# Weight rows of 4 KB and half-split down chunks for the narrow expert items

### What does this kernel compute?

```python
gu = x_blk @ w_gate_up[e] + b_gate_up[e]
g = jnp.minimum(gu[:, :D_EXPERT], SWIGLU_LIMIT)
u = jnp.clip(gu[:, D_EXPERT:], -SWIGLU_LIMIT, SWIGLU_LIMIT)
act = (u + 1.0) * (g * jax.nn.sigmoid(SWIGLU_ALPHA * g))
return act @ w_down[e] + b_down[e]
```

### What was edited?

For items below 128 columns a weight transfer takes half of the rows, whole rows of 1024 columns (4 KB), in place of 512 columns (2 KB) of all rows. All four gate chunks then come before the four up chunks, and the first two down chunks are unsplit and the last two split. Two transfers that together hold the gates (or ups, or downs) start together, once their whole pair has been used. A class of 120 columns is added between 128 and 112. Wider items keep rows of 2 KB, and the loads for the item after the last wide one change over. In the staging buffers, three of 32 KB replace six of 16 KB.

```diff
-WIDTHS = (256, 192, 184, 176, 168, 160, 152, 144, 136, 128, 112, 96)
+WIDTHS = (256, 192, 184, 176, 168, 160, 152, 144, 136, 128, 120, 112, 96)
-HALVES = 128
+SLIM = 128
...
+def rows_of(a, e, q):
+
+    r = slice(q % 2 * D // 2, (q % 2 + 1) * D // 2)
+    if q < 4:
+        src = a.w_gate_up[0][bass.ds(e, 1), r, q // 2 * D:(q // 2 + 1) * D]
+    else:
+        src = a.w_down[0][bass.ds(e, 1), r, :]
+    return src.rearrange("o (k p) n -> p (o k) n", p=P)
+
+
+def by_columns(w_st, q):
+    return w_st[q // 2][:, :, q % 2 * D // 2:(q % 2 + 1) * D // 2]
+
+
+def by_rows(w_st, q):
+    return w_st[q // 2][:, q % 2 * KT // 2:(q % 2 + 1) * KT // 2, :]
+
+
+IN_TURN = (0, 2, 1, 3)
...
+        def staged_sy(eng, c, n, w):
+            if long(w):
+                for h in range(2):
+                    eng.wait_ge(w_in[2 * (c // NP) + h], 16 * n)
+            else:
+                eng.wait_ge(w_in[slot(c)], 16 * n)
...
+        def long(w):
+            return fast and w < SLIM
+
+        def split_down(w):
+            if not fast:
+                return ()
+            return range(NP) if w > SLIM else range(NP // 2, NP) if long(w) else range(NP // 2)
...
+        def chunk_of(c, w):
+
+            if long(w):
+                return c < NP, c % NP
+            return c % 2 == 0, c // 2
...
+            def load(e, q, by_row=False):
+                to, src = (by_rows(w_st, q), rows_of(a, e, q)) if by_row else (by_columns(w_st, q), columns_of(a, e, q))
+                sp.dma_start(to, src).then_inc(w_in[q], 16)
...
+                def load_up(i, e_next, by_row):
+                    if not by_row:
+                        sp.wait_ge(lo_s, NG * i + 7)
+                        load(e_next, 2)
+                    sp.wait_ge(lo_s, NG * i + 8)
+                    for q in range(2 if by_row else 3, 4):
+                        load(e_next, q, by_row)
+
+                def load_later(i, by_row):
+                    e_later = expert(sp, i + 2)
+                    if not by_row:
+                        sp.wait_ge(lo_s, NG * i + NG + 3)
+                        load(e_later, 0)
+                    sp.wait_ge(lo_s, NG * i + NG + 4)
+                    for q in range(0 if by_row else 1, 2):
+                        load(e_later, q, by_row)
...
+                    def behind(lo, hi, down_free, per_item):
+                        with sp.If(hi > lo):
+                            with sp.Fori(lo, hi) as i:
+                                e_next = expert(sp, i + 1)
+                                load_up(i, e_next, True)
+                                load_later(i, True)
+                                sp.wait_ge(down_free, per_item * i + per_item)
+                                for q in range(4, 6):
+                                    load(e_next, q, True)
+                            sp.nop()
...
+                    behind(ends[1], ends[2], down_lo_s, NP)
+                    behind(ends[2], n_items - 1, down_free_s, 1)
```

More of the change, by code:

```diff
@@ L1372, in stage_d @@
         eid_s, eid_mm, items_s = sem("eid_s"), sem("eid_mm"), sem("items_s")
+        ends_step = sem("ends_step")
         zeroed = sem("zeroed")
@@ L1389, in _ @@
             pool.wait_ge(zeroed, 1)
+            step = Chain(pool, ends_step)
+            pool.wait_ge(items_s, 1)
+            wide = upto[0:1, WIDTHS.index(SLIM), E_ - 1:E_]
+            for k in range(3):
+                step(pool.tensor_scalar(ends_f[:, k:k + 1], wide, float(k - 2), 0.0, ALU.add, ALU.max))
+            step(pool.tensor_scalar(ends_f[:, 3:4], upto[0:1, NV - 1, E_ - 1:E_], -1.0, None, ALU.add))
+            step(pool.tensor_scalar(ends_f[:, 0:3], ends_f[:, 0:3], ends_f[0:1, 3:4], None, ALU.min))
+            step(pool.tensor_copy(m.ends[:], ends_f[:, 0:3]))
         @block.scalar
@@ L1470, in _ @@
             dve.tensor_copy(m.bounds[:], upto[0:1, :, E_ - 1])
-            last_wide = WIDTHS.index(HALVES)
-            dve.scalar_tensor_tensor(out=m.n_wide[:], in0=upto[0:1, NV - 1, E_ - 1:E_], scalar=-1.0,
-                                     in1=upto[0:1, last_wide, E_ - 1:E_], op0=ALU.add, op1=ALU.min)
             dve.wait_ge(row_mm, 1)
@@ L1522, with columns_of @@
 FIRST_SLOTS = 2
-def weights_of(a, e, q):
+def columns_of(a, e, q):
     n = 512
@@ L1553, in slot, with place @@
         return (c // 4) * 2 + c % 2 if c < NG else 4 + (c - NG) // 2
-    def part(c):
-        return (c // 2) % 2 if c < NG else c % 2
+    def place(c):
+        return IN_TURN[c % NP] if c < NG else c - NG
     with ExitStack() as ctx:
@@ L1562, in sem @@
             return ctx.enter_context(nc.semaphore(tag + "_" + name))
-        w_st = m.w_st if fast else [at(f"w_st{i}", [P, KT, 2 * CW], F32, 16 * KIB * i) for i in range(NSLOT)]
+        w_st = m.w_st if fast else [at(f"w_st{i}", [P, KT, D], F32, 32 * KIB * i) for i in range(NSLOT // 2)]
         o = 16 * NSLOT
@@ L1586, in stage_e @@
                     for q, n in enumerate(("gate", "up")))
+        gate_slim = [at(f"gate_slim{i}", [P, 2, P], F32, (176 + i) * KIB) for i in range(NP)]
         bias = at("bias", [P, 24], F32, 202 * KIB)
@@ L1599, in stage_e @@
                               for n in ("p_g", "p_u", "p_d", "p_t"))
+        p_gu = p_g + p_u
         w_in = m.w_in if fast else [sem(f"w_in{i}") for i in range(NSLOT)]
@@ L1630, in stage_e, with gate_of, columns, gate_at @@
         p_gate = p_d[0][:, :, 0:SLOTB]
[L1632 to L1636, removed]
+        def long(w):
[4 more added lines that the diff above has]
+            return range(NP) if w > SLIM else range(NP // 2, NP) if long(w) else range(NP // 2)
+        def gate_of(j, w):
+            return (gate_slim[j] if long(w) else gate[j % 2])[:, :, 0:w]
+        def columns(j, w):
+            return IN_TURN[j] if long(w) else j
+        def chunk_of(c, w):
+            if long(w):
+                return c < NP, c % NP
+            return c % 2 == 0, c // 2
+        def gate_at(j, w):
+            return j if long(w) else 2 * j
+        def up_at(j, w):
+            return NP + j if long(w) else 2 * j + 1
+        def bank_of(c, w):
+            return p_gu[c % NP] if long(w) else (p_g if c % 2 == 0 else p_u)[c // 2 % 2]
         def parts_of(w):
-            return (a_hi, a_lo) if w > HALVES else (a_slim_hi, a_slim_lo)
-        def ring(c, w):
-            return c % RING if halves(w) else c % RI
+            return (a_hi, a_lo) if w > SLIM else (a_slim_hi, a_slim_lo)
+        def ring(c):
+            return c % RING
         EARLY = 2
@@ L1713, in run, with load_down, among_wide @@
+                def load_down(i, e_next, half):
+                    sp.wait_ge(down_lo_s, NP * i + 2 * half + 2)
+                    load(e_next, 4 + half)
                 if fast:
+                    ends = [sp.value_load(m.ends[0:1, k:k + 1], min_val=0, max_val=ITEMS - 1) for k in range(3)]
                     e1 = expert(sp, 1)
[L1716 to L1719, removed]
+                    with sp.If(ends[1] > 0):
+                        sp.wait_ge(lo_s, 3)
+                        load(e1, 0)
+                        sp.wait_ge(lo_s, 4)
+                        load(e1, 1)
+                        sp.nop()
+                    with sp.If(ends[1] < 1):
+                        sp.wait_ge(lo_s, 4)
+                        for q in range(2):
+                            load(e1, q, True)
+                        sp.nop()
+                    def among_wide(lo, hi, by_row):
+                        with sp.If(hi > lo):
+                            with sp.Fori(lo, hi) as i:
+                                e_next = expert(sp, i + 1)
+                                load_up(i, e_next, False)
+                                load_down(i, e_next, 0)
+                                load_later(i, by_row)
+                                load_down(i, e_next, 1)
+                            sp.nop()
+                    def behind(lo, hi, down_free, per_item):
+                        with sp.If(hi > lo):
+                            with sp.Fori(lo, hi) as i:
+                                e_next = expert(sp, i + 1)
+                                load_up(i, e_next, True)
[3 more added lines that the diff above has]
+                                    load(e_next, q, True)
+                            sp.nop()
+                    with sp.If(ends[0] > 0):
+                        with sp.Fori(0, ends[0]) as i:
+                            e_next = expert(sp, i + 1)
+                            load_up(i, e_next, False)
+                            load_down(i, e_next, 0)
+                            load_later(i, False)
+                            load_down(i, e_next, 1)
+                        sp.nop()
+                    among_wide(ends[0], ends[1], True)
+                    behind(ends[1], ends[2], down_lo_s, NP)
+                    behind(ends[2], n_items - 1, down_free_s, 1)
@@ L1723, in run @@
                         load(e0, q)
[L1725 to L1736, removed]
```

(155 more changed lines are left out.)

10 lines of the change are left out of this document (5 added, 5 removed).

### What does the profiler show before the change?

One profiled execution on the slowest core, in us unless ns is written; L12 is line 12 of the kernel. 1 busy time (PEld: TensorE's weight loads), 2 busy tenths in 40 slices (PEclk: granted clock), 3 DMA queues, 4 the chain that ended last, 5 costly groups with the idle time before them and its releaser, 6 DMA issues.

```text
span 1880.5 us, 53844 instructions
## 1 busy us (share of the span) xinstructions
PE 1800.9 (96%) x21814; PEld 1650.7 (88%) x21814; DVE 1402.1 (75%) x2678; ACT 1231.7 (65%) x1649; POOL 411.4 (22%) x304
## 2 busy tenths in 40 slices
PE   8999998998987999999999999999999999999996
PEld 7777765666876999999999999999999999999996
DVE  5553637775258888888888899999889877757755
ACT  6565327873114777777777788877777776656654
POOL 4000000001003212111112332333122224434433
PEclk9999999999988999999999999999999999999998
DMA  5211101004438988889999999999999999999994
GB/s 153 56 44 39 30 24 45 2 1 142 142 120 295 369 293 308 304 302 320 325 320 322 328 313 343 344 336 345 373 375 365 372 372 374 377 375 372 362 370 134
DMA packets 251408, 479.07 MB, mean 255 GB/s; under 512 B 17312, under 2 KB 38096, under 8 KB 251264
## 3 DMA queue, kind: packets, MB, share of 16 engines
q1 hardware_dynamic: 231040, 443.59, 64.9%
q0 software_dynamic: 20256, 33.94, 7.6%
HBM read 466.96 MB, written 47.19 MB: 273 GB/s over the span
## 4 chain that ended last, share of the span: by engine, by line
PE 50%; issue 6%; DVE 6%; ACT 4%; DMA 2%; DVEq 0%; SPq 0%; POOLq 0%; ACTq 0%; POOL 0%
PE E_p_d L2254 9%; PE E_p_g L2242 5%; PE E_p_g L2245 5%; PE E_p_g L2244 5%; PE E_p_u L2242 5%; PE E_p_u L2245 5%; PE E_p_u L2244 5%; PE E_p_d L2242 3%; PE E_p_d L2245 3%; PE E_p_d L2244 3%; DVE E_w_lo L1996 3%; DMA E_w_st<-in_w_down 2%; PE E_p_t L2180 2%; PE E_p_t L2195 2%; ACT E_w_hi L1869 2%
## 5 line engine op out<-in xcount | busy, mean ns | idle before, releaser
L1996 DVE SCALAR_TENSOR_TENSOR E_w_lo<-E_w_st,E_w_hi 128x2048 f16<-128x2048 f32 x336 | 767.2, 2283 | 31.7 <-ACT E_w_hi L1869 30.5
L1869 ACT ACTIVATE E_w_hi<-E_w_st 128x2048 f16<-128x2048 f32 x336 | 639.0, 1907 | 20.3 <-PEq L1325 16.8
L2242 PE MATMUL E_p_u<-E_x_hi,E_w_hi 128*128 128x128 f16 (+9 forms) x2048 | 366.9, 222 | 1.5 <-DVE E_w_lo L1996 1.4
L2244 PE MATMUL E_p_g<-E_x_lo,E_w_hi 128*128 128x128 f16 (+9 forms) x2048 | 366.9, 222 | 0.5 <-issue 0.5
L2242 PE MATMUL E_p_g<-E_x_hi,E_w_hi 128*128 128x128 f16 (+9 forms) x2048 | 366.9, 222 | 0.0
L2245 PE MATMUL E_p_g<-E_x_hi,E_w_lo 128*128 128x128 f16 (+9 forms) x2048 | 366.9, 222 | 0.0
L2245 PE MATMUL E_p_u<-E_x_hi,E_w_lo 128*128 128x128 f16 (+9 forms) x2048 | 366.8, 222 | 0.0
L2244 PE MATMUL E_p_u<-E_x_lo,E_w_hi 128*128 128x128 f16 (+9 forms) x2048 | 366.8, 222 | 0.0
L1799 POOL DMA_INDIRECT out<-E_y_rows,E_idx_out x66 | 152.6, 2312 | 488.0 <-ACT E_y_rows L1887 467.1
L2242 PE MATMUL E_p_d<-E_a_hi,E_w_hi 128*128 128x160 f16 (+6 forms) x1024 | 210.6, 231 | 6.9 <-DVE E_a_lo L2090 3.5
L2245 PE MATMUL E_p_d<-E_a_hi,E_w_lo 128*128 128x160 f16 (+6 forms) x1024 | 210.5, 231 | 0.0
(11 more groups left out here) (419 smaller groups left out, 3487.2 us busy)
## 6 DMA issues: line engine op xcount, KB each, us to landing
E_w_st<-in_w_gate_up SPq DMA_DIRECT2D x130, 2048.0 KB, 13.5
E_w_st<-in_w_down SPq DMA_DIRECT2D x64, 2048.0 KB, 18.7
A_w_st<-in_w_in SPq DMA_DIRECT2D x20, 512.0 KB, 4.0
A_x_rows<-in_x SPq DMA_DIRECT2D x8, 512.0 KB, 7.9
C_x_res<-in_x SPq DMA_DIRECT2D x8, 512.0 KB, 4.7
x_rows<-C_x SPq DMA_DIRECT2D x8, 512.0 KB, 5.2
out<-C_x SPq DMA_DIRECT2D x8, 512.0 KB, 5.9
h_rows<-C_h SPq DMA_DIRECT2D x8, 512.0 KB, 4.5
```

The costliest lines, as they stand in the source:

```text
L1869: act.activation(w_hi[r][:], staged(c), ACT.Copy, scale=SW).then_inc(hi_s if c < NG else down_hi_s, 1)
L1996: dve.scalar_tensor_tensor(out=w_lo[r][:], in0=staged(c), scalar=SW, in1=w_hi[r][:], op0=ALU.mult, op1=ALU.subtract, accum_out=total[:, c: ...
L2242: pe.matmul(o_, wh, hi[:, k, 0:w], start=h == 0 and k == 0, stop=False, skip_group_check=True)
L2244: pe.matmul(o_, wh, lo[:, k, 0:w], start=False, stop=False, skip_group_check=True)
```

### How long did it take before?

| | |
|---|---|
| median of 3 runs | 1878.76 us (1878.45 to 1881.33) |
| the profiled execution: time, span | 1882.29 us, 1880.5 us |
| TensorE, its weight load | 1800.9 us (96%), 1650.7 us (88%) |
| VectorE, ScalarE, GpSimd | 1402.1 us (75%), 1231.7 us (65%), 411.4 us (22%) |
| DMA | 479.07 MB, mean 255 GB/s |
| items at 128 columns; at 112 and 96 | 1290 to 1513 us; 1513 to 1864.5 us |

### What was predicted before the run?

It took TensorE and the DMA to bind items below 128 columns together. Gains of 24 us (TensorE) and 4 (new class), less 9 (stalls on low parts), made 19 us: 1860 us, range 1846 to 1876.

### What happened to the run time?

Change in run time: +7.4%.

The changed kernel takes 2020.33 us (median of four runs, 2015.49 to 2021.97) against 1878.61 us before: a ratio of 1.0744, 95% interval 1.0727 to 1.0761, or 142 us slower. The profiled execution took 2021.97 us, with a span of 2020.2 us.

A forecast was written before the change was run, and what follows sets the result against it.

The forecast's parts named there:

- the coarser loading would be covered: Weight loading in pairs: staging frees in coarser steps, but split-chunk buffers and slack before the next gates should cover it; no loss counted.
- the sum: Whole kernel: 24 us from lighter TensorE work, plus 4, less 9 for stalls, makes 19 us gained.
- The strongest way to the other side: Thin items: 4 KB rows no faster, full VectorE delays chunks, loads wait about 1 us per item; about 1890 us; slower 0.09.
- TensorE's saving: Items below 128 columns: two of four down chunks become split, saving about 2.4 us per item, 24 us for ten.
- the class of 120 columns: New class takes up to six items from the 128-column class; guess of three, gaining 1 to 2 us each.
- Transfers in rows of 4 KB are faster: Thin items' DMA: 400 GB/s in place of 376, so an item's traffic takes 33.2 us in place of 35.
- a third of the gain: Thin items: VectorE near 32.3 us of an expected 33.5, so likely stalls on low parts; 9 us taken off.

### Why was the prediction wrong?

I forecast 1860 us, faster; the kernel took 2020.33, slower by 142 us. Point by point:

- **What failed: that the coarser loading would be covered.** I wrote that loading in pairs frees the staging in coarser steps and that the ring (the buffers of split chunks) and the slack before the next gates should cover it, so that the sum has no term for it. I didn't walk through the queue's program against the new moment of the splits. The single queue issues in program order: the next item's ups, the later item's gates, the next item's downs. It waits to issue the gates until all gates of the next item have been split. Before, the splits that it waited for, of the next item's first four chunks, came ahead of the down results. In the changed kernel they come after the two down splits and between the down results, so the downs of the next item are issued only after the downs of this one have landed and been used, and they stand behind 4 MB of gates: 25 us of transfer plus 21 us of work, one after the other, 46.4 us per narrow item against 35.5 before.
- **The main cause, shown:** the down transfers went out late and behind the later item's gates. With them moved ahead of the gates in the queue's program (the order mended), and nothing else changed, the kernel took 1867.8 us, 152.5 less. With the down transfers ahead but issued no earlier than the gates were, it took 1932.96 us, so the place in the queue and the moment of issue both count, 87 and 65 us. The queue of the changed kernel stood for up to 28.8 us at a wait for VectorE's low parts, with the down issues behind it. The page DMA: Bandwidth & Descriptors of the Trainium skill states in Anatomy of one DMA — SWDGE (gpsimd) path that any wait for a semaphore "happens on the issuing sequencer before dispatch". That section follows a transfer issued by GpSimd; the trace agrees for this queue, which SyncE issues. That the moved splits closed the loop is read from the timelines of both kernels; no run moved them back.
- **The strongest way to the other side that I named** (rows of 4 KB no faster, VectorE full, about 1 us per item lost, 1890 us) had the coarse loading in it, but as a small wait and not as a closed loop. It lost some 11 us per item.
- **TensorE's saving held.** I counted 2.37 us for a split down chunk against 3.56 unsplit; a split one took 2.36 us with the order mended, where TensorE was busy for 1766.3 us in all, against 1800.9 before. In the changed kernel as it stands it was busy for 1800.6 us, part of them at the lower clock. Three items went to the class of 120 columns, as guessed.
- **Transfers in rows of 4 KB are faster, but less than I took.** I assumed 400 GB/s from peaks of single slices; over eleven items it was 391, against 373 in the same kernel with rows of 2 KB. An item moved 13.5 MB, so it took 34.5 us and not 33.5. With the order mended the longer rows were worth 19 us (1867.8 against 1886.82), and without them the kernel was slower than before by 0.43%.
- **VectorE was not the bound.** I took off a third of the gain for it. It worked 31.4 us per item; with the order mended it had 91% of the item, and the DMA set the pace: an item took 36.1 us with rows of 2 KB at 373 GB/s and 34.5 with rows of 4 KB at 391, with nearly the same work on the engines.
- With the order mended, the gain over the kernel before (1879.35 us beside it) is 11.5 us where my sum had 19. In the traces, from item end to item end, the three items of 120 columns took 105.9 us in place of 110.3, within the 1 to 2 us each that I had guessed; the nine after them took 309.7 in place of 320.0, 1.1 us less each, where the sum had 2.4 and, with a third taken off, 1.6. The DMA's 34.5 us per item stand where I had put 33.5 and some stalls of VectorE.
- For one item of 96 columns before I gave 34.7 us; its stretch has five in 174.50 us, 34.9 each, and the trace has 35.15 from one item's end to the next. No term of the sum rests on it.

### What carries over to other kernels?

When a change moves the moment at which a buffer is freed, go through the program of the queue that refills it, wait by wait: a transfer behind a wait for another buffer is as late as that buffer. Look for loops in which a transfer's issue depends on the landing of the one before it; such a loop costs the whole transfer per turn while the DMA shows free time. And issue the transfers in the order in which their buffers come free, spread over the item: two large pairs sent at one moment make the second late whichever it is.

### What was not expected of the hardware?

Rows of 4 KB against rows of 2 KB, everything else equal, gave 391 against 373 GB/s with the DMA full, 5% more. In the changed kernel TensorE's granted clock fell from 1.00 to 0.87 in the narrow items, a mean of stretches at 2.4 and at 1.2 GHz (1.00 from 1720 to 1730 us, 0.50 from 1750 to 1756), after waits of 11 to 13 us for the down weights; the 64 matmuls of two unsplit down chunks then took 10.00 us, where the pace before (96 in 5.35 + 5.78 us) makes 7.4. It was at most a small part of the loss: such matmuls stand on the chain that ended last in five of the thirteen turns of the loop, and turns with and without them are alike, 45 to 47 us. With the order mended the clock was back at 0.99.
